# A hybrid S5, pooling and SwiGLU block on eight cores: first loads in halves, a new order of the four programs, lambda's top level split over two engines

## The chip, the cores and the metric

One Trainium2 chip, 8 cores, which do not exchange anything: each core computes 64 of the 512 tokens and reads all weights itself. The metric is device time in microseconds of the slowest core, the median over runs. In this text TensorE is PE in the rows, VectorE DVE, ScalarE ACT, GpSimd POOL, and SyncE SP, which issues the DMAs.

## The reference, cut to what matters

```python
h = rms_norm(x, norm_mix)
proj = h @ w_in;  u = proj[..., :1024];  v = proj[..., 1024:]
# s5_mixer(u): 64 groups of 16 channels, 64 complex states each
lam_bar = exp(lam * step);  b_bar = ((lam_bar - 1) / lam) * b
states = scan(s[t] = lam_bar * s[t-1] + b_bar @ u[t])       # over all tokens
y = real(c @ states) + d_skip * u;  g = gelu(y)
y_ssm = g * sigmoid(g @ w_glu + b_glu)
# pool_mixer(v): 4 groups, trailing windows 2/4/8/16, mean minus token
y_pool = (pooled @ w_pool + b_pool) * pool_scale
x = x + concat([y_ssm, y_pool]) @ w_out
x = x + (silu(n(x) @ w_gate) * (n(x) @ w_up)) @ w_down       # n: rms_norm, norm_ffn
out = rms_norm(x, norm_final)
```

Everything is float32: x is 512 x 2048, w_in 2048 x 2048, w_gate and w_up 2048 x 5632, w_down 5632 x 2048.

## The kernel before, in words

**Tiles and stream.** All weights are laid out as 1 MB tiles of 128 x 2048 numbers. `tile_stream` lists 173 tiles in the order in which they are loaded: 41 before the feed-forward part (8 `u`, 8 `v`, 4 `rows` of x, 1 `pool`, 4 `glu`, 16 `out`) and 132 in it (`gate`, `up`, `down`). `RAW_SLOT` gives each tile one of 20 slots in SBUF. Slots 0 to 3 are free from the start. Slots 6 to 13 lie where the normalized x is kept (H_hi, H_lo, 16 blocks of 128 channels), and slot 14 where w_hi is; they come free one after the other as the last four u tiles, u(1,0) to u(1,3), are used. Slots 4, 5 and 15 to 19 hold state-space tables until later.

**SyncE** issues every DMA in program order: `load(n)` (line 450) waits for the tile that had the slot before, and for the region where that is its first use, and then issues. What stands behind a waiting load waits too.

**u.** The state of a core depends on all tokens in front of its own, so u is computed for all 512 tokens; v only for the core's own 64 and a halo of 16. For accuracy a weight w is split into w_hi (a rounded copy, by ScalarE, `hi(c)`, half a tile at a time, three buffers) and w_lo = w - w_hi (VectorE, `lo(c)`), and x into H_hi and H_lo (`x_hi`, `x_lo`). A u tile u(half, q) is 16 blocks of 3 matmuls (lines 1408 to 1410): 4 blocks of 128 channels by 4 blocks of 128 tokens.

**Pooling first.** v is linear in x, so the kernel pools x (`xp`, line 1302: 16 matmuls on the tokens near the core's own, 80 rows, each two records in the trace), ScalarE copies the result from PSUM into XP (line 557), and the v tiles are multiplied with XP (line 1279). `xp` fills four banks and then waits for the copies.

**State space.** VectorE builds, in four rounds of 8 pairs of groups, a table of powers of lambda (`lam`, lines 722 to 758): it doubles the table seven times, each time by two products and a sum; the seventh time in two halves. TensorE turns it (`lamTr`, `lamTi`, line 1310), multiplies it with U (`Z`, line 1346), the u of the tokens in front, and computes b.u of the own tokens (`bu`, line 1331). VectorE then rotates (`rot`), adds the state in front (`front`) and scans the own tokens (`own`); `C` (line 1355) is the output product. U is copied from PSUM by ScalarE (line 535), scaled by each token's 1/rms, for which the sums of squares of the four `rows` tiles (line 563) are needed.

**Order.** Each engine's order is written out by hand. TensorE goes through `PE_FIRST`: the 8 u tiles, out 8 to 15, glu, out 0 to 7, then the rest; `place(tile, block, job)` hangs small jobs behind a block of a u tile or a row of another.

Of the kernel before, what the change touches and what calls it, by code (L numbers as in the profile page):

```python
# [1573 lines left out]
```

## Time and profile before

| | us |
|---|---|
| three runs | 643.09, 647.45, 650.27; median 647.45 |
| the profiled run, its time | 644.58 |
| its span, slowest core (2) | 643.0 |
| spans of the other cores | 632.6 to 639.2 |
| TensorE busy, VectorE busy, ScalarE busy | 495.5, 192.0, 91.1 |
| DMA: 190.80 MB | 297 GB/s over the span |

The page's 40 slices show in tenths how busy each engine and the DMA were, 16.1 us a slice. The chain of waits follows the end backwards: 39% of the span is the DMA queue of SyncE (the engine stands at an issue since the queue is full), 36% TensorE, 13% waiting for a DMA to land, 6% VectorE. A line's group shows busy time, mean duration and idle time in front. "Releaser" is what ended a wait.

### The profile page before, as it was taken

The numbers are of one execution on the slowest core, as the hardware profiler recorded it, in microseconds if no ns is written. First come the engines' busy times: TensorE is split into PE (matmuls) and PEld (weight loads), VectorE is DVE, ScalarE is ACT, GpSimd is POOL, SyncE is SP. The second block draws the span as 40 slices with busy tenths as digits, with TensorE's granted clock in tenths as the row PEclk, the third lists the DMA queues.
The fourth block names the chain that finished last, engine by engine and source line by source line (L and its number), as shares of the span: only waits on it lengthen the run. The fifth ranks groups of instructions, "written<-read, shape, count | busy, mean of one in ns | idle before, by whom it ended". The sixth has DMA issues, their size and how long they took to land.

```text
span 643.0 us, 8233 instructions; the slowest of 8 cores (632.6 to 643.0 us)
## 1 busy us (share of the span) xinstructions
PE 495.5 (77%) x3154; PEld 298.0 (46%) x3154; DVE 192.0 (30%) x453; ACT 91.1 (14%) x149; POOL 3.8 (1%) x7
## 2 busy tenths in 40 slices
PE   0899997999989539999997777776666666767663
PEld 0666776788754423664543342433333232433421
DVE  3876886688888740200000000000000000000001
ACT  3742364111221001200000000000000000000002
POOL 0010000000000000000000000000000000000000
PEclk9999997997989859988888888888999999898997
DMA  8968965065699999999999999999999999999981
GB/s 244 339 247 289 336 202 173 2 208 184 209 308 314 330 345 320 328 341 341 347 346 339 326 343 341 348 345 323 342 342 344 345 342 328 344 341 341 346 288 47
DMA packets 26646, 190.80 MB, mean 297 GB/s; under 512 B 2976, under 2 KB 2976, under 8 KB 3744
## 3 DMA queue, kind: packets, MB, share of 16 engines
q1 hardware_dynamic: 26608, 190.28, 87.9%
q8 instruction: 26, 0.43, 0.3%
q14 instruction: 12, 0.10, 0.1%
HBM read 189.74 MB, written 0.52 MB: 296 GB/s over the span
## 4 chain that ended last, share of the span: by engine, by line
SPq 39%; PE 36%; DMA 13%; DVE 6%; issue 3%; ACT 2%; DVEq 0%; ACTq 0%
SPq L450 39%; PE ps L1256 14%; DMA raw<-weights 12%; PE ps L1408 4%; PE ps L1409 4%; PE ps L1410 4%; PE ps L1331 3%; PE ps L1302 2%; PE ps L1346 2%; PE ps L1279 2%; DMA near<-x_near 1%; PE ps L1310 1%; ACT U L535 1%; DVE lam L758 1%; DVE lam L733 1%
## 5 line engine op out<-in xcount | busy, mean ns | idle before, releaser
L1256 PE MATMUL ps<-raw,H 128*64 128x256 f32 x1408 | 185.7, 417 | 59.3 <-DMA raw<-weights 59.3
L1256 PEld LDWEIGHTS ps<-raw,H 128*64 128x64 f32 x1408 | 116.4, 148 | 132.2 <-issue 92.1
L1256 PE MATMUL ps<-raw,F 128*64 128x512 f32 x352 | 92.7, 652 | 32.4 <-DMA raw<-weights 32.2
L1156 DVE SCALAR_TENSOR_TENSOR fr<-ps,fin,sl 128x256 f32<-128x256 f32 x11 | 5.3, 484 | 343.4 <-PE ps L1256 343.4
L1256 PEld LDWEIGHTS ps<-raw,F 128*64 128x64 f32 x352 | 26.4, 144 | 85.6 <-issue 85.2
L1408 PE MATMUL ps<-w_hi,H_hi 128*128 128x512 f32 x128 | 53.7, 419 | 0.0
L1409 PE MATMUL ps<-w_lo,H_hi 128*128 128x512 f32 x128 | 51.4, 401 | 0.0
L1410 PE MATMUL ps<-w_hi,H_lo 128*128 128x512 f32 x128 | 51.0, 398 | 0.0
L635 ACT COPY F<-ps 128x256 f32<-128x256 f32 x11 | 4.1, 372 | 182.6 <-PE ps L1264 182.6
L1408 PEld LDWEIGHTS ps<-w_hi,H_hi 128*128 128x128 f32 x128 | 25.1, 196 | 7.8 <-issue 2.3
L1302 PE MATMUL ps<-pms,near 80*128 80x256 f32 x32 | 14.0, 638 | 18.4 <-ACT pms L552 18.4
L628 ACT ACTIVATE sl<-ps,fin 128x256 f32<-128x256 f32 x11 | 5.2, 473 | 157.6 <-PE ps L1256 157.5
L1410 PEld LDWEIGHTS ps<-w_hi,H_lo 128*128 128x128 f32 x128 | 24.9, 194 | 5.5
L1409 PEld LDWEIGHTS ps<-w_lo,H_hi 128*128 128x128 f32 x128 | 25.1, 196 | 4.8
L498 ACT CAST w_hi<-raw 128x1024 fp32r<-128x1024 f32 x16 | 16.4, 1045 | 43.2 <-PE ps L1410 27.1
L841 DVE TENSOR_TENSOR w_lo<-raw,w_hi 128x1024 fp32r<-128x1024 f32 x16 | 19.4, 1224 | 9.1 <-ACT w_hi L498 7.9
L1302 PEld LDWEIGHTS ps<-pms,near 80*128 80x128 f32 x32 | 10.6, 335 | 21.1 <-issue 18.4
L1331 PE MATMUL ps<-u_ownT,bb 32*128 32x64 f32 x128 | 18.9, 291 | 1.3
L1331 PEld LDWEIGHTS ps<-u_ownT,bb 32*128 32x128 f32 x128 | 16.9, 202 | 5.3 <-issue 5.3
L1256 PE MATMUL ps<-raw,pmx 128*64 128x512 f32 x64 | 17.0, 680 | 1.4 <-ACT U L535 1.4
L1279 PE MATMUL ps<-raw,XP 128*64 128x256 f32 x128 | 15.4, 384 | 1.5 <-DMA raw<-weights 1.5
L1256 PE MATMUL ps<-raw,u_ownT 128*64 128x512 f32 x64 | 14.2, 595 | 1.1 <-DVE u_ownT L1128 1.1
(164 smaller groups left out, 352.9 us busy)
## 6 DMA issues: line engine op xcount, KB each, us to landing
raw<-weights SPq DMA_DIRECT2D x169, 1024.0 KB, 33.0
xs<-xT SPq DMA_DIRECT2D x4, 1024.0 KB, 14.7
raw<-x_rows SPq DMA_DIRECT2D x4, 1024.0 KB, 10.2
bb<-blocks SPq DMA_DIRECT2D x1, 1536.0 KB, 13.8
near<-x_near SPq DMA_DIRECT2D x1, 640.0 KB, 7.1
c_in<-c_in SPq DMA_DIRECT2D x1, 512.0 KB, 11.4
res_row<-x_own SPq DMA_DIRECT2D x1, 512.0 KB, 12.9
gfin<-norm_final SPq DMA_DIRECT2D x2, 256.0 KB, 13.6
```

The lines of the kernel that those rows point to most:

```text
L450: sp.dma_start(raw[slot][:, :], src).then_inc(raw_full[slot], 16)
L498: nc.scalar.copy(w_hi[c % 3][:, :], raw[RAW_SLOT[n]][:, cols]).then_inc(hi_done, 1)
L535: nc.scalar.activation(U[rows, U_INDEX[b], :], ps[rows, b, :], ACT.Copy, scale=rtok[rows, b:b + 1]) \
L841: nc.vector.tensor_tensor(w_lo[slot][:, cols], raw[slot][:, cols], w_hi[c % 3][:, :].bitcast(f32), sub) \
L1256: ins = mm(ps[OWN * h:OWN * h + OWN, bank, at_:at_ + n], stationary, moving[:, n * h:n * h + n], start=first, stop=last)
L1279: ins = mm(ps[OWN * h:OWN * h + OWN, 4, 256 * half:256 * half + 256], XP[:, kt, OWN * (2 * half + h):OWN * (2 * half + h) + OWN], raw[RAW_ ...
L1302: ins = mm(ps[:, 4 + k // 2 % 4, 256 * (k % 2):256 * (k % 2) + 256], near[:, P * k:P * k + P], pms[:, :], start=True, stop=True)
L1331: ins = mm(ps[:, 6 + c, OWN * k:OWN * k + OWN], bb[rows, o + P * n:o + P * n + P], u_ownT[rows, n, :], start=True, stop=True)
L1346: ins = mm(ps[64 * q:64 * q + 64, 4 + c, 64 * k:64 * k + 64], lamT[:, c, k, 64 * q:64 * q + 64], U[:, :, col:col + GCH], start=True, stop= ...
L1408: mm(o, H_hi[:, kt, ts_], w, start=kt == 0, stop=False)
L1409: mm(o, H_hi[:, kt, ts_], wl, start=False, stop=False)
L1410: ins = mm(o, H_lo[:, kt, ts_], w, start=False, stop=kt == KT - 1)
```

## The change

Five things are edited.

1. The first u tile and the first quarter of x are loaded in halves, half of each right behind x_near, with semaphores of their own. `x_hi` and `x_lo` take ranges of blocks. TensorE starts with u and pools x behind block 7 of u(0,0).
2. Tile stream, slots, the order of the `rows` tiles and the orders on ScalarE, VectorE, SyncE and the places on TensorE are new. `PE_FIRST` is the same.
3. The seventh doubling of each lambda table is no longer two products and a sum on VectorE: ScalarE makes one product per pair (`lam_scaled`, 8 small activations), VectorE adds the other with 16 fused steps (`lam end`), at a later place in its program.
4. TensorE starts with eight 128x512 float32 matmuls of the constants into an unused bank.
5. ScalarE runs an activation on a one-column scratch where a function of another table set comes next (Sqrt at the start, Sigmoid, Sqrt, Silu, Sqrt), so that the set is loaded there.

```diff
 
-    t = [("u", 0, 0), ("rows", 3, 0), ("u", 0, 1), ("v", 0, 0), ("v", 0, 1), ("v", 0, 2), ("v", 0, 3), ("v", 1, 0),
-         ("rows", 2, 0), ("v", 1, 1), ("v", 1, 2), ("u", 0, 2), ("v", 1, 3), ("rows", 1, 0), ("pool", 0, 0),
-         ("u", 0, 3), ("rows", 0, 0), ("u", 1, 0), ("u", 1, 1), ("u", 1, 2), ("u", 1, 3), ("out", 8, 0),
-         ("glu", 0, 0), ("out", 9, 0), ("out", 10, 0), ("glu", 1, 0), ("out", 0, 0), ("out", 11, 0), ("out", 12, 0),
-         ("out", 1, 0), ("out", 13, 0), ("out", 14, 0), ("out", 15, 0), ("out", 2, 0), ("glu", 0, 1), ("out", 3, 0),
-         ("glu", 1, 1), ("out", 4, 0), ("out", 5, 0), ("out", 6, 0), ("out", 7, 0)]
+    t = [("u", 0, 0), ("u", 0, 1), ("rows", 3, 0), ("v", 0, 0), ("v", 0, 1), ("v", 0, 2), ("v", 0, 3), ("v", 1, 0),
+         ("v", 1, 1), ("v", 1, 2), ("v", 1, 3), ("u", 0, 2), ("rows", 0, 0), ("u", 0, 3), ("pool", 0, 0),
+         ("rows", 1, 0), ("rows", 2, 0), ("out", 0, 0), ("u", 1, 0), ("u", 1, 1), ("u", 1, 2), ("glu", 0, 0),
+         ("out", 1, 0), ("out", 8, 0), ("u", 1, 3), ("glu", 1, 0), ("out", 9, 0), ("glu", 0, 1), ("glu", 1, 1),
+         ("out", 2, 0), ("out", 3, 0), ("out", 10, 0), ("out", 11, 0), ("out", 12, 0), ("out", 13, 0), ("out", 4, 0),
+         ("out", 14, 0), ("out", 15, 0), ("out", 5, 0), ("out", 6, 0), ("out", 7, 0)]
...
-RAW_SLOT = [4, 9, 5, 0, 1, 2, 3, 0, 1, 2, 3, 0, 1, 2, 3, 1, 2, 2, 3, 0, 1, 2, 6, 10, 3, 7, 11, 0, 8, 12, 1, 9, 13, 2, 14, 10,
-            3, 0, 1, 8, 9, 13, 4, 6, 7, 18, 19, 15, 16, 5, 17, 14, 3, 11, 12, 2, 10]
+RAW_SLOT = [4, 5, 9, 0, 1, 2, 3, 0, 1, 2, 3, 0, 1, 2, 3, 1, 3, 1, 0, 3, 2, 0, 6, 10, 3, 7, 11, 2, 8, 12, 3, 9, 13, 14, 10, 11,
+            9, 13, 14, 10, 4, 9, 13, 18, 19, 0, 7, 15, 16, 5, 17, 2, 8, 1, 6, 12, 3, 11]
...
-ROW_ORDER = [3, 2, 1, 0]
+ROW_ORDER = [3, 0, 1, 2]
```


The slots and the stream are tables of numbers; the places and the orders are these:

```diff
-        place(AT["u", 0, 0], -1, ("xp", 0))
-        place(AT["u", 0, 0], 3, ("v", 0))
-        place(AT["u", 0, 0], 7, ("v", 1))
+        place(AT["u", 0, 0], 7, ("xp", 0))
+        place(AT["u", 0, 0], 11, ("v", 0))
+        place(AT["u", 0, 0], 11, ("v", 1))
         place(AT["u", 0, 0], 11, ("v", 2))
-        place(AT["u", 0, 0], 11, ("v", 3))
+        place(AT["u", 0, 0], 15, ("v", 3))
         place(AT["u", 0, 0], 15, ("v", 4))
         place(AT["u", 0, 1], 3, ("v", 5))
-        place(AT["u", 0, 1], 7, ("v", 6))
+        place(AT["u", 0, 1], 3, ("v", 6))
...
+        place(AT["u", 0, 1], 11, ("PLt", 0))
+        place(AT["u", 0, 2], 3, ("pool", 0))
+        place(AT["u", 0, 2], 11, ("lamTr", 0))
+        place(AT["u", 0, 2], 15, ("lamTi", 0))
         place(AT["u", 0, 3], 15, ("jpool", 0))
-        place(AT["u", 0, 3], 15, ("lamTr", 1))
-        place(AT["u", 0, 3], 15, ("Z", 0))
-        place(AT["u", 0, 3], 15, ("lamTi", 1))
-        place(AT["u", 1, 0], 3, ("ut", 0))
+        place(AT["u", 1, 0], 3, ("Z", 0))
+        place(AT["u", 1, 0], 3, ("lamTr", 1))
+        place(AT["u", 1, 0], 3, ("lamTi", 1))
+        place(AT["u", 1, 0], 7, ("ut", 0))
...
-        place(AT["u", 1, 1], 15, ("Z", 1))
+        place(AT["u", 1, 2], 3, ("Z", 1))
+        place(AT["u", 1, 2], 7, ("lamTr", 2))
+        place(AT["u", 1, 2], 15, ("lamTi", 2))
...
         place(AT["u", 1, 3], 3, ("C", 0))
-        place(AT["u", 1, 3], 15, ("lamTr", 2))
         place(AT["u", 1, 3], 15, ("C", 1))
-        place(AT["u", 1, 3], 15, ("lamTi", 2))
-        place(AT["out", 8, 0], 3, ("ut", 1))
-        place(AT["out", 8, 0], 3, ("Z", 2))
-        place_bu(2, *((AT["out", 9, 0], 3),) * 4)
-        place(AT["out", 13, 0], 3, ("lamTr", 3))
-        place(AT["out", 15, 0], 3, ("lamTi", 3))
-        place_bu(3, *((AT["glu", 0, 0], 3),) * 4)
-        place(AT["glu", 1, 0], 3, ("Z", 3))
+        place(AT["u", 1, 3], 15, ("ut", 1))
+        place_bu(2, *((AT["out", 8, 0], 3),) * 4)
+        place(AT["out", 10, 0], 3, ("Z", 2))
+        place(AT["out", 12, 0], 3, ("lamTr", 3))
+        place(AT["out", 13, 0], 3, ("lamTi", 3))
+        place_bu(3, *((AT["out", 15, 0], 3),) * 4)
+        place(AT["out", 15, 0], 3, ("Z", 3))
```


```diff
+            sp.dma_start(xs[:, 0:2, :], xT[0, :, 0:2]).then_inc(x_first, 16)
+            sp.dma_start(raw[RAW_SLOT[AT["u", 0, 0]]][:, 0:2 * NW], weights[0, :, 0:2 * NW]).then_inc(u_first, 16)
+            sp.dma_start(raw[RAW_SLOT[0]][:, 2 * NW:], weights[0, :, 2 * NW:]).then_inc(raw_full[RAW_SLOT[0]], 16)
+            sp.dma_start(xs[:, 2:4, :], xT[0, :, 2:4]).then_inc(x_full[0], 16)
+            for n in range(1, 3):
                 load(n)
             sp.dma_start(c_in[:, :, :, :], c_raw_in).then_inc(c_full, 16)
-            load(13)
+            load_x(1)
+            load(3)
+            load_x(2)
+            for n in range(4, 14):
+                load(n)
             load_x(3)
-            for n in range(14, 20):
+            for n in range(14, 17):
...
-            for n in range(20, 41):
+            for n in range(17, 41):
                 load(n)
```


```diff
+            def table_set(f):
+
+                nc.scalar.activation(scratch[:, :], scratch[:, :], f)
+
+            def lam_scaled(r):
+
+                act.wait_ge(lam_low, r + 1)
+                for k in range(RK):
+                    nc.scalar.activation(lam[:, :, k, 0:P // 2], lam[:, :, k, P // 2:P], ACT.Copy,
+                                         scale=lp[:, 6, 0, RK * r + k:RK * r + k + 1]).then_inc(lam_scl, 1)
...
+            act.wait_ge(scratch_rdy, 1)
+            table_set(ACT.Sqrt)
             small_act("near sq", 0)
+            x_hi(0, 1)
+            hi(0)
             small_act("near root", 0)
-            hi(0)
-            x_hi(0)
+            x_hi(1, 4)
+            small_act("trig", 0)
+            hi(1)
             small_act("pms", 0)
-            x_hi(1)
-            hi(1)
-            small_act("trig", 0)
+            hi(2)
+            hi(3)
+            x_hi(4, 8)
+            small_act("rows", 3)
             for r in range(8):
                 small_act("xp", r)
-            small_act("rows", 3)
-            hi(2)
-            x_hi(2)
-            hi(3)
-            small_act("rows", 2)
+            x_hi(8, 12)
             hi(4)
```


```diff
             settle()
-            for i in range(7):
+            for i in range(6):
                 for ks in lam_parts(i):
                     dst, t = lam_products(eng, step, tmp, r, i, ks)
                     settle()
                     last = eng.tensor_tensor(dst, dst, t, add)
-                    if ks.stop < RK or i < 6:
+                    if i < 5:
                         step(last)
                         settle()
-            last.then_inc(lam_rdy, 1)
+            last.then_inc(lam_low, 1)
...
+                elif kind == "lam end":
+                    for k in range(RK):
+                        dve.wait_ge(lam_scl, RK * r + k + 1)
+                        low, ks = slice(P // 2, P), slice(RK * r + k, RK * r + k + 1)
+                        for c in range(2):
+                            ins = nc.vector.scalar_tensor_tensor(
+                                out=lam[:, c, k, 0:P // 2], in0=lam[:, 1 - c, k, low], scalar=lps[:, 6, c, ks],
+                                in1=lam[:, c, k, 0:P // 2], op0=mult, op1=add)
+                    ins.then_inc(lam_rdy, 1)
                     dve.wait_ge(lam_rdy, r + 1)
```


```diff
             parameters_step()
+            parameters_until_phase()
             near_mean_square()
-            parameters_until_phase()
+            lo(0)
+            x_lo(0, 1)
             near_root()
-            lo(0)
-            x_lo(0)
-            x_lo(1)
+            x_lo(1, 4)
             lo(1)
             parameters_after_phase()
+            power_chain(nc.vector, step, settle)
+            x_lo(4, 8)
             lo(2)
-            power_chain(nc.vector, step, settle)
-            x_lo(2)
             small_dve("ph", 0)
             lo(3)
+            x_lo(8, 12)
             lo(4)
-            lo(5)
             small_dve("lam", 0)
-            x_lo(3)
-            lo(6)
             dve.wait_ge(c_full, 16)
             wait_tile(dve, V_DONE)
             output_products(nc.vector, step, settle)
             dve.wait_ge(c_prod, 1)
+            lo(5)
+            small_dve("lam end", 0)
+            lo(6)
+            x_lo(12, 16)
+            lo(7)
...
-            small_dve("skip", 1)
             small_dve("front", 1)
             lo(15)
+            small_dve("lam", 3)
+            small_dve("y", 0)
             small_dve("own", 1)
-            small_dve("y", 0)
             small_dve("ph", 2)
             small_dve("y", 1)
-            small_dve("lam", 3)
             small_dve("rot", 2)
-            small_dve("skip", 3)
+            small_dve("lam end", 3)
             small_dve("front", 2)
...
+            pe.wait_ge(cs_full, 16)
+            for _ in range(8):
+                mm(ps[:, 7, :], ident, cs[:, 0:NW], start=True, stop=True)
```


On **ScalarE**, at the start (near is x_near, the tokens for pooling; pms the scaled pooling matrix; raw_50 and raw_51 the first two u tiles, raw_55 rows 3). Before:

```order
L549 ACTIVATE stok<-vtok 80x1
L498 CAST w_hi_43<-raw_50 128x1024
L505 ACTIVATE H_hi<-xs,consts 128x512 x4
L552 ACTIVATE pms<-consts,rtok 80x256
L505 ACTIVATE H_hi<-xs,consts 128x512 x4
L498 CAST w_hi_44<-raw_50 128x1024
L541 ACTIVATE par<-par 128x32
L542 ACTIVATE par<-par 128x32
L557 ACTIVATE XP<-ps,consts 128x256 x16
L563 ACTIVATE raw_55,vtok<-raw_55 128x2048
L498 CAST w_hi_45<-raw_51 128x1024
```

Now:

```order
L530 ACTIVATE H_hi<-xs,consts 128x512
L520 CAST w_hi_43<-raw_50 128x1024
L574 ACTIVATE stok<-vtok 80x1
L530 ACTIVATE H_hi<-xs,consts 128x512 x3
L566 ACTIVATE par<-par 128x32
L567 ACTIVATE par<-par 128x32
L520 CAST w_hi_44<-raw_50 128x1024
L577 ACTIVATE pms<-consts,rtok 80x256
L520 CAST w_hi_45<-raw_51 128x1024
L520 CAST w_hi_43<-raw_51 128x1024
L530 ACTIVATE H_hi<-xs,consts 128x512 x4
L588 ACTIVATE raw_55,vtok<-raw_55 128x2048
L582 ACTIVATE XP<-ps,consts 128x256 x16
```

The second quarter of x (four H_hi blocks), two w_hi halves and the squares of rows 3 have moved from behind the XP copies to in front of them.

On **TensorE**, at the end of u(0,3) and the start of u(1,0) (pm_sb is the pooled mix, L1264/L1315 a transpose; lam the table being turned, U its partner in Z). Before:

```order
L1264 MATMUL ps<-consts,pm_sb 128x128 x4
L1310 MATMUL ps<-consts,lam 128x128 x8
L1346 MATMUL ps<-U,lamT 64x64 x32
L1310 MATMUL ps<-consts,lam 128x128 x8
L1408 MATMUL ps<-w_hi_45,H_hi 128x512
L1409 MATMUL ps<-w_lo_68,H_hi 128x512
L1410 MATMUL ps<-w_hi_45,H_lo 128x512
```

Now, from the same place,

```order
L1315 MATMUL ps<-consts,pm_sb 128x128 x4
L1462 MATMUL ps<-w_hi_45,H_hi 128x512
L1463 MATMUL ps<-w_lo_66,H_hi 128x512
L1464 MATMUL ps<-w_hi_45,H_lo 128x512
L1462 MATMUL ps<-w_hi_45,H_hi 128x512
```

and after those four blocks:

```order
L1464 MATMUL ps<-w_hi_45,H_lo 128x512
L1397 MATMUL ps<-U,lamT 64x64 x32
L1361 MATMUL ps<-consts,lam 128x128 x16
L1462 MATMUL ps<-w_hi_45,H_hi 128x512
```

Z and the lambda transposes are four u blocks later, and the two lambda transposes stand together.

On **SyncE**, at the place where u(1,3) has been used up (raw_47 was u(1,3) before, raw_49 now; both are followed by slots 9, 13 and others; raw_46 + k is slot k). Before, from out 13 on:

```order
L450 DMA raw_47<-weights 128x2048
L450 DMA raw_55<-weights 128x2048
L450 DMA raw_59<-weights 128x2048
L450 DMA raw_48<-weights 128x2048
L450 DMA raw_60<-weights 128x2048
L450 DMA raw_56<-weights 128x2048
L450 DMA raw_49<-weights 128x2048
L450 DMA raw_46<-weights 128x2048
```

Now, from out 3 on:

```order
L456 DMA raw_49<-weights 128x2048
L456 DMA raw_55<-weights 128x2048
L456 DMA raw_59<-weights 128x2048
L456 DMA raw_60<-weights 128x2048
L456 DMA raw_56<-weights 128x2048
L456 DMA raw_57<-weights 128x2048
L456 DMA raw_55<-weights 128x2048
L456 DMA raw_59<-weights 128x2048
```

Before, the fourth of these (raw_48, slot 2) takes the slot of out 8; now the fourth (raw_60, slot 14) hangs on u(1,3) like the three in front of it.

## Rows read from the trace of the kernel before

**Rows 1.** GB/s that the DMA moved, 40 slices, from the page

```profile
GB/s 244 339 247 289 336 202 173 2 208 184 209 308 314 330 345 320 328 341 341 347 346 339 326 343 341 348 345 323 342 342 344 345 342 328 344 341 341 346 288 47
```

**Rows 2.** Stretches: length; PE, PEld, DVE, ACT, POOL busy; clock; DMA; GB/s

```profile
0.00:90.00 90.00, 69.53 (x344) 51.33 (x345) 62.13 (x188) 39.81 (x60) 2.01 (x5) 1.00 0.84 277
90.00:190.00 100.00, 91.83 (x654) 74.95 (x653) 80.20 (x168) 27.80 (x40) 0.52 (x1) 0.91 0.58 182
200.00:631.00 431.00, 321.60 (x2114) 166.94 (x2110) 37.77 (x76) 19.85 (x42) 0.00 (x0) 0.89 0.98 334
18.00:31.00 13.00, 12.61 (x30) 10.04 (x31) 11.31 (x36) 10.19 (x22) 0.00 (x0) 1.00 0.99 345
```

**Rows 3.** Chain of waits, 600 to 632: start us, us, what

```profile
600.49 30.93 DMA raw<-weights
```

**Rows 4.** SyncE over time (start us, us, what, count); landing of L450

```profile
161.96 1.28 SPq L450 DMA_DIRECT2D raw<-weights  x3
...
173.73 1.37 SPq L450 DMA_DIRECT2D raw<-weights  x3
...
180.44 17.12 SPq L450 DMA_DIRECT2D raw<-weights  x5
...
DMA to landing us min/median/max: 6.0/11.2/31.7
```

**Rows 5.** Chain of waits at 18 us; TensorE in order of time, 35 us

```profile
18.39 13.99 PE ps L1302 x32
...
35.17 0.59 PE L1409 MATMUL ps<-w_lo,H_hi 128*128 128x512 f32 x1
35.59 0.40 PE L1410 MATMUL ps<-w_hi,H_lo 128*128 128x512 f32 x1
35.83 0.40 PE L1408 MATMUL ps<-w_hi,H_hi 128*128 128x512 f32 x1
```

**Rows 6.** ScalarE in order of time, 12 to 35 us

```profile
12.41 1.03 ACT L498 CAST w_hi<-raw 128x1024 fp32r<-128x1024 f32 x1
...
18.75 2.56 ACT L505 ACTIVATE H_hi<-xs,consts 128x512 fp32r<-128x512 f32 x4 [0.50 <-DMA xs<-xT]
...
23.81 3.00 ACT L557 ACTIVATE XP<-ps,consts 128x256 f32<-128x256 f32 x8
...
33.21 1.91 ACT L563 ACTIVATE raw<-raw 128x2048 f32<-128x2048 f32 x1
```

**Rows 7.** TensorE from 66 to 184; window 104:109 of cores 2 and 0

```profile
65.98 0.87 PE L1279 MATMUL ps<-raw,XP 128*64 128x256 f32 x6 [1.54 <-DMA raw<-weights]
...
104.79 3.68 PE L1346 MATMUL ps<-U,lamT 128*64 128x64 f32 x64 [3.22 <-ACT U L535]
...
109.94 1.94 PE L1310 MATMUL ps<-consts,lam 128*128 128x128 f32 x8 [1.48 <-ACT lamT L577]
...
173.49 1.04 PE L1310 MATMUL ps<-consts,lam 128*128 128x128 f32 x8
...
181.75 2.09 PE L1346 MATMUL ps<-U,lamT 128*64 128x64 f32 x64 [0.39 <-issue]
...
104.00:109.00 5.00, 3.68 (x64) 3.52 (x64) 3.19 (x3) 2.81 (x4) 0.00 (x0) 0.50 0.28 84
...
104.00:109.00 5.00, 3.53 (x71) 3.24 (x67) 2.79 (x7) 4.09 (x8) 0.00 (x0) 1.00 0.04 15
```

**Rows 8.** VectorE: top lambda step; groups by shape; 126.6 to 163.7

```profile
74.22 0.69 DVE L758 TENSOR_TENSOR lam<-lam,hT 128x512 f32<-128x512 f32 x1
...
L1156 DVE SCALAR_TENSOR_TENSOR fr<-ps,fin,sl 128x256 f32<-128x256 f32 x11 | 5.3, 484 | 343.4 <-PE ps L1256 343.4
...
L741 DVE SCALAR_TENSOR_TENSOR powers<-powers 128x64 f32<-128x64 f32 x8 | 1.8, 224 | 0.9 <-DVE powers L744 0.2
...
126.60:163.70 37.10, 36.65 (x216) 30.95 (x216) 33.12 (x60) 4.71 (x5) 0.00 (x0) 0.91 0.53 171
```

**Rows 9.** ScalarE in order of time, after the last weights

```profile
636.23 1.28 ACT L715 ACT_TABLE_LOAD   x1 [1.07 <-DVE fin L1239]
```

More of the change, by code:

```diff
@@ L178, in emit @@
     y_sb = keep("y_sb", [2, OWN])
+    scratch = keep("scratch", [1])
     gain, gffn = cs[:, C_GAIN:C_GAIN + KT], cs[:, C_GFFN:C_GFFN + KT]
@@ L246, in emit @@
         out_stored = sem("out_stored")
+        x_first = sem("x_first_two_blocks_full")
+        u_first = sem("u_first_half_tile_full")
+        scratch_rdy = sem("act_scratch_cleared")
+        lam_low = sem("lam_table_lower_half_ready")
+        lam_scl = sem("lam_pair_scaled")
         h_hi = sem("x_hi_done")
@@ L351, in emit @@
         place(AT["glu", 0, 1], 3, ("jglu", 0))
-        place(AT["out", 0, 0], 3, ("jglu", 1))
+        place(AT["out", 1, 0], 3, ("jglu", 1))
         place(AT["out", 7, 0], 3, ("jres", 0), ("jres", 1))
@@ L490, in _ @@
         def _(act):
+            def table_set(f):
[5 more added lines that the diff above has]
+                                         scale=lp[:, 6, 0, RK * r + k:RK * r + k + 1]).then_inc(lam_scl, 1)
             def hi(c):
                 n = U_TILES[c // 2]
-                act.wait_ge(raw_full[RAW_SLOT[n]], 16 * RAW_USE[n])
+                if c:
+                    act.wait_ge(raw_full[RAW_SLOT[n]], 16 * RAW_USE[n])
+                else:
+                    act.wait_ge(u_first, 16)
                 if c > 2:
@@ L498, in hi, with x_hi @@
                 nc.scalar.copy(w_hi[c % 3][:, :], raw[RAW_SLOT[n]][:, cols]).then_inc(hi_done, 1)
-            def x_hi(q):
-                act.wait_ge(x_full[q], 16)
-                if q == 3:
-                    wait_tile(act, BEFORE_H3)
-                for k in range(4 * q, 4 * q + 4):
+            def x_hi(first, end):
+                for k in range(first, end):
+                    if k < 2:
+                        act.wait_ge(x_first, 16)
+                    elif k % 4 == 0 or k == 2:
+                        act.wait_ge(x_full[k // 4], 16)
+                    if k == 12:
+                        wait_tile(act, BEFORE_H3)
                     nc.scalar.activation(H_hi[:, k, :], xs[:, k, :], ACT.Copy, scale=gain[:, k:k + 1]).then_inc(h_hi, 1)
@@ L656, in _ @@
             small_act("v", 0)
-            small_act("rows", 1)
-            x_hi(3)
+            small_act("rows", 0)
             small_act("pl", 0)
             hi(6)
+            x_hi(12, 16)
+            lam_scaled(0)
+            small_act("rows", 1)
             hi(7)
-            small_act("rows", 0)
+            small_act("rows", 2)
             small_act("lamTr", 0)
+            small_act("lamTi", 0)
+            small_act("root", 0)
+            small_act("pm", 0)
+            small_act("cf", 0)
             hi(8)
-            small_act("root", 0)
-            small_act("cf", 0)
-            small_act("lamTi", 0)
-            small_act("pm", 0)
+            lam_scaled(1)
             u_rows(0)
+            u_own_rows(0)
             hi(9)
@@ L677, in _ @@
             hi(11)
+            lam_scaled(2)
+            rho(0)
             hi(12)
             hi(13)
-            rho(1)
             hi(14)
             hi(15)
+            rho(1)
+            small_act("lamTr", 2)
+            lam_scaled(3)
+            small_act("lamTi", 2)
+            u_own_rows(1)
+            u_rows(1)
             small_act("gelu", 0)
-            u_own_rows(1)
-            small_act("lamTr", 2)
-            u_rows(1)
-            small_act("lamTi", 2)
             small_act("ut", 1)
@@ L695, in _ @@
             small_act("gelu", 3)
+            table_set(ACT.Sigmoid)
             small_act("gl", 0)
@@ L699, in _ @@
             small_act("sg", 1)
+            table_set(ACT.Sqrt)
             small_act("rsq", 0)
@@ L702, in _ @@
             small_act("root2", 0)
+            table_set(ACT.Silu)
             for i in range(FB):
@@ L705, in _ @@
                 small_act("F", i)
+            table_set(ACT.Sqrt)
             for b in range(2):
@@ L803, in _ @@
         def _(gp):
+            nc.gpsimd.memset(scratch[:, :], 1.0).then_inc(scratch_rdy, 1)
             gp.wait_ge(xp_done, 8)
@@ L842, in lo, with x_lo @@
                     .then_inc(lo_done, 1)
-            def x_lo(q):
-                for k in range(4 * q, 4 * q + 4):
+            def x_lo(first, end):
+                for k in range(first, end):
                     dve.wait_ge(h_hi, k + 1)
@@ L1183, in _ @@
             dve.wait_ge(c_prod, 1)
+            lo(5)
[3 more added lines that the diff above has]
+            lo(7)
             token_mean()
-            lo(7)
             small_dve("lam", 1)
             token_rstd()
+            lo(8)
             small_dve("pmx", 0)
             step(nc.vector.memset(rho_t[:, :, 0:1], 0.0))
-            lo(8)
+            small_dve("lam end", 1)
             lo(9)
@@ L1193, in _ @@
             small_dve("lam", 2)
+            small_dve("skip", 0)
+            lo(11)
+            small_dve("skip", 1)
             small_dve("rot", 0)
-            lo(11)
+            small_dve("lam end", 2)
             small_dve("front", 0)
@@ L1217, in _ @@
             small_dve("front", 3)
+            small_dve("skip", 2)
+            small_dve("skip", 3)
+            small_dve("y", 2)
             small_dve("own", 3)
-            small_dve("y", 2)
             small_dve("y", 3)
```

17 lines of the change are left out of this document (1 added, 16 removed).

## The prediction

> **What bounds the kernel now.** I read the 40 slices first. The DMA moves about 340 GB/s from slice 14 on; before that it has holes, the deepest in slices 6 to 10, counted from 0 [rows 1]. So the last two thirds are paced by the weight stream, and what is lost is lost early. The windows put numbers on it: 277 GB/s over the first 90 us, 182 over the next 100, 334 from 200 to 631 [rows 2]. Against 334, the first stretch loses 90 x (1 - 277/334) = 15 us of transfer and the second 100 x (1 - 182/334) = 45 us. The chain of waits agrees: its last link before the final tiles is one weight transfer issued at 600.49 that lands 30.93 later, at 631.4, behind a full queue [rows 3]. Then 11.6 us of tail follow to 643.0.
>
> So the end is: the moment from which the queue never runs dry, plus the bytes left. Which moment? The queue issues in program order, each tile waiting for its slot. Until TensorE has read the second half of the u tiles, slots 6 to 14 hold H. The issues come in bursts of three, at 161.96 and 173.73 when u(1,2) and u(1,3) are used up, and then a run of five from 180.44 [rows 4]. Call the last burst's time T13, 173.7. It starts with tile 30 of 0 to 172, so 143 tiles and 1 MB of small loads remain. One 1.05 MB tile at 334 GB/s takes 3.14 us. A transfer into an empty queue lands after 6.0 us at best [rows 4], so 173.7 + 6.0 + 143 x 3.14 = 628.7; it was 631.4, so some 2.7 us of idling or latency lie after T13. Everything the change does must reach the end through T13, through that 2.7, or through the tail.
>
> T13 is TensorE's: it is busy 91.8 of the 100 us from 90 to 190 [rows 2]. TensorE's first work is at 18.39, the pooling of x, 14 us [rows 5]. There and in the first u matmuls one 512-column step takes 0.43 us; later it takes 0.23 [rows 5]. That is 1.2 and 2.4 GHz: the granted clock has no entry before 35 us (windows there read 1.00), but the spacing shows the lower level up to 35.6.
>
> **The change, step by step** (times of core 2; its run took 644.58, 2.9 under the median 647.45).
>
> 1. *Start.* u_first (half a tile) and x_first come third and fourth in the queue; the bytes up to them are what had landed with the first u tile, before ACT's cast of it began at 12.41 [rows 6]. A table load of 1.28 us, like the one in [rows 9], stood before near's squares and now runs while near is on its way; the squares end near 10.7, H_hi block 0 at 11.4, the cast at 12.5. VectorE now does all parameters before near's mean, about 12.9; one w_lo and one H_lo block, about 1.2 and 0.7, bring TensorE's first u matmul to 14.8. The eight warm-up matmuls start at 4.6; one 256-column f32 one took two records of 0.43, so a 512-column one costs 1.7 at the lower clock, 0.85 at the upper. All eight: 6.8 to 13.7, ending between 11.4 and 18.3. u starts at 14.8 or at 18.3.
> 2. *Pooling x, behind eight u blocks.* 24 u matmuls take 5.6 to 10.2, so pooling begins between 20.4 and 28.5. It fills four PSUM banks and then needs ACT's copies, and those now stand behind the second x quarter's H_hi and the squares of rows 3. That quarter has 6.8 MB ahead of and with it; 4.14 MB had landed by 18.7 [rows 6], and 2.65 MB more at 345 GB/s [rows 2] are 7.7 us: 26.4. Then 2.6 of H_hi, 1.9 + 0.2 of squares [rows 6]: first copy from 31.0, first bank free at 31.9. TensorE stalls 3 to 8 us there. The rest of pooling ends at 38.7 at the lower clock or, ACT-paced at 3.00 for eight copies [rows 6], at 35.3 at the upper. Now 36 u matmuls are done at 43 or at 38; before, the same work would have stood at 36.7 + 24 x 0.23 = 42.3. **Term: 0** (ends -2 and +5). The low end is the nearer one: an idle time of 3.2 us had the granted clock at 0.50 in 104 to 109 [rows 7], and pooling did not raise it in 13.4 us [rows 5].
> 3. *v, u(0,1) to u(0,3).* Same matmuls. A wait for a v tile, 1.54 us [rows 7], goes as v(1,3) is loaded four places earlier; against that, transposing lambda's imaginary table waits for ACT, which has rows 2 in front (1 us), and b.u follows its transposed u with no matmul between (0.5). **Term: 0.**
> 4. *End of u(0,3).* Before: 3.2 us waiting for U, because the token rstd sat behind the whole second lambda table, then Z, then 1.5 more, then lambda imaginary [rows 7]. Now the mixing's transposes (0.6) are all that lies between; u(1,0) starts as ACT empties each bank, and Z comes after four blocks. About 1.6 of 4.7 us remain. **Term: -3.**
> 5. *Clock there.* Z took 3.68 at the lower clock against 2.09 at the upper; lambda imaginary 1.94 against 1.04 [rows 7]; twelve u matmuls 4.2 against 2.9. With u matmuls on both sides I take it as up: 1.6 + 0.9 + 1.2. **Term: -3.7** (0 to -3.7).
> 6. *Third lambda pair* moves from behind T13 to before it: 2 x 1.04 [rows 7]. **Term: +2.1.**
> 7. *b.u 1 and Z 1* no longer touch, u blocks lie between: at most the 1.6 of Z and some u. **Term: -1** (0 to -2.5).
> 8. *Top lambda level.* Six VectorE steps of 0.69 at 0.79 spacing, 4.4 us [rows 8], become sixteen 128x64 steps; the nearest row has 0.224 for that shape [rows 8], so 3.6; lower end 16 at its spacing of about 0.15, 2.4; upper end the 0.48 of a 128x256 step read from PSUM: 7.7. ACT gets eight small copies, at most 0.375 each: 3.0. From the first b.u to the last w_lo VectorE had 37.1 us, busy 33.1 [rows 8], and TensorE wanted that w_lo some 4 us later; the stretch grows by 3 to 8, while TensorE's grows by step 6's 2. **Term: 0**, end +3.
> 9. *After T13.* Four tiles instead of three are issued at once, and none waits for out 8 as tile 33 did. In exchange TensorE waits for own states 1, which now lie behind the fourth lambda table (6.7 us): out 8 comes 5 to 7 us after T13, as before. Counting on, each later slot comes free at least 3 us before the stream needs it. **Term: -2** of the 2.7 (0 to -2.7).
> 10. *Other table loads.* The Sqrt load of 1.28 in the tail [rows 9] now runs while the last weights arrive. **Term: -1.3.** The Sigmoid and Silu ones lie beside the stream: 0.
>
> Step 10 by the Trainium skill: "ScalarE: Activation LUTs", section "What ACT_TABLE_LOAD costs", gives 1.28 us for the load, which the trace has too, and as much again for a drain in front of it, 2.66 together. By that rule the term would be -2.7; ACT had been idle before this load [rows 9], so the drain has nothing to wait for.
>
> The sum for T13 is -5.6; with steps 9 and 10, **-8.9 us**: 635.7 for the profiled run, 638.5 for a median like 647.45.
>
> Step 2 by the skill: "TensorE: Matmul & The Clock Gate", section "What's actually happening", has the clock rise soon after matmuls start and fall when TensorE idles. The second half agrees with core 2 between 104 and 109. The first does not fit pooling x, 80 rows at 0.43 for 13.4 us. By the rule the warm-up would get the clock up and u would start at 14.8; the copies from 31.0 stay what decides.
>
> **Rivals.**
> - *The clock survives the stall.* If the warm-up matmuls do not raise it, u starts at 18.3, raises it itself (it did within 4 us) and pooling stalls for 3 us only; 3.2 us of idle time did not cost core 0 its clock [rows 7]. T13 gains 5 more: -13.5, 634. For: the first u matmuls did raise it. Against: core 2 lost it after 3.2 us. 0.20.
> - *The gain is eaten between 60 and 160.* VectorE was busy 80 of the 100 us from 90 to 190 [rows 2]. With lambda steps at their upper end (8), and ACT standing in front of the lambda copies with a w_hi or U copy behind it, 3 to 5 us return; also u(1,0) is loaded behind the blocks and out 0. Then -4: 643.5. If the change did nothing for T13 at all, the tail's 1.3 is left: 646. Together 0.26.
> - *Slower.* Pooling restarts at the lower clock and the clock does not come back in the mixture of u and v matmuls that follows, where before it rose on twelve u matmuls in a row. Place: from 39 us to the end of u(0,1), 60 u matmuls at +0.20 and eight v tiles at +1.9: +27, less 9: 18 slower, 665. It is slower by 1% from 15.4 of those 27 us on: all eight v tiles at the lower clock give that. Against: u matmuls outnumber v and raised it in 3.8 us. With a lesser form of it (+8): 0.09.
> - Forecast: 0.45.
>
> **Numbers.** A measurement of this kernel tells 1%, 6.5 us, from no change. Of the forecast's 0.45 a tenth lies short of 6.5. Faster: 0.41 + 0.20 = 0.61; same: 0.04 + 0.26 = 0.30; slower: 0.09. Range: low end all bounds good, 5 + 1.5 + 0.7 + 0.6 beyond -8.9 and a little run spread, 629; high end above the eaten case, 648.
>
> **What would show it.** TensorE: u at 14.8 to 18.3, an idle time inside the pooling ended by ACT's XP copy at about 32; U waits at the end of u(0,3) under 2 us; Z at 2.1, not 3.7. SyncE: bursts at u(1,1), (1,2), (1,3) about 5.6 us sooner, the last of four tiles. GB/s at 334 or more without a hole after it. No table load after the last weights. It is wrong if the burst after u(1,3) comes at 170 or later, or if GB/s dips after it.

## The result: 0.85% slower, and the profile after

| | before | after |
|---|---|---|
| runs | 20 | 20 |
| median, us | 646.38 | 650.06 |
| lowest and highest, us | 641.17, 651.6 | 646.33, 663.98 |
| ratio after / before | | 1.0085, 95% interval 1.0064 to 1.0105 |
| profiled run, its time, us | 644.58 | 651.68 |
| its span, slowest core, us | 643.0 (core 2) | 650.2 (core 3) |
| spans of the other cores, us | 632.6 to 639.2 | 642.8 to 647.8 |

The forecast was 638.5 with a range from 629 to 648. The kernel became slower: by the ratio 0.0085 x 646.4 = 5.5 us, by the two medians 3.7 us. The ratio is taken over the executions in the fast state alone, so it is not the quotient of the medians over all twenty, 1.0057. Its interval excludes no change, but 0.85% is less than the 1% that was set as "no change" beforehand. The time lies above the range.

The page of the changed kernel (share of busy time with counts, the granted clock and the GB/s in 40 slices of 16.3 us, and the shares of the chain of waits):

```profile
PE 502.8 (77%) x3170; PEld 300.9 (46%) x3170; DVE 188.3 (29%) x493; ACT 101.3 (16%) x186; POOL 3.9 (1%) x8
...
PEclk9879999788958856888888889999999999999998
...
GB/s 232 336 209 307 303 266 156 2 175 214 195 250 280 328 345 347 310 337 345 338 347 336 331 342 342 346 339 334 339 345 342 339 327 332 347 341 346 344 294 53
...
SPq 42%; PE 24%; DMA 18%; DVE 10%; issue 4%; ACT 2%; DVEq 0%; ACTq 0%
```

The shape is that of [rows 1]: a stream at about 340 GB/s from slice 13 or 14 on, and holes ahead of it. Slice 7 is still empty, and slices 8 to 11 hold on average 209 GB/s, against 227 before. The windows say the same (columns: window, length; PE, PEld, DVE, ACT and POOL busy; clock; DMA share; GB/s):

```profile
0.00:90.00 90.00, 72.46 (x343) 50.87 (x344) 59.79 (x190) 40.91 (x66) 2.11 (x6) 0.91 0.86 272
90.00:190.00 100.00, 93.92 (x583) 74.07 (x581) 76.36 (x191) 35.95 (x68) 0.52 (x1) 0.87 0.51 169
200.00:631.00 431.00, 317.44 (x2176) 166.93 (x2174) 43.45 (x96) 22.07 (x47) 0.00 (x0) 0.91 0.99 337
```

Against [rows 2] the stream from 200 us on is not slower: 337 against 334 GB/s. From 90 to 190 us 169 GB/s were moved instead of 182, while TensorE was busy 93.9 us instead of 91.8. The count of its records, 583 against 654, says little: 64 of the difference are the small matmuls of Z 2, which ran at 181.75 before [rows 7] and now come at 200.65, behind this window. The first sign of trouble is the granted clock of the window, 0.87 where it was 0.91.

The profiled slowest core is 2 before and 3 after, so I read the same moments on all eight cores of either profiled run and took the medians (us; the last column is the change from row to row, that is, what each stretch gave or took):

| moment, median of 8 cores | before | after | later by | this stretch |
|---|---|---|---|---|
| first u matmul | 31.7 | 16.7 | -15.0 | |
| pooling of x ends | 32.2 | 40.3 | +8.1 | |
| u(0,0) ends | 52.3 | 52.6 | +0.3 | +0.3 |
| u(0,1) ends | 73.0 | 73.8 | +0.8 | +0.5 |
| u(0,2) ends | 88.9 | 91.3 | +2.4 | +1.6 |
| u(0,3) ends | 99.8 | 103.5 | +3.7 | +1.3 |
| u(1,0) starts | 110.2 | 104.6 | -5.6 | -9.3 |
| u(1,0) ends | 127.7 | 134.4 | +6.7 | +12.3 |
| u(1,1) ends | 138.6 | 145.3 | +6.7 | 0.0 |
| u(1,2) ends | 159.4 | 165.8 | +6.4 | -0.3 |
| u(1,3) ends (T13) | 171.2 | 178.4 | +7.2 | +0.8 |
| last weights land | 625.9 | 635.7 | +9.8 | +2.6 |
| end of the span | 637.5 | 646.1 | +8.6 | -1.2 |

These two executions lie 8.6 us apart in the median core, which is more than the timed runs do: the one before is 1.8 us under its median, the one after 1.6 over. The table tells where the difference sits; its size is good to some 3 to 5 us, no better. Between 45 and 180 us TensorE stood at its lower clock for 11.9 us before and for 19.0 us after, the median of the eight cores. Ahead of 45 us the records cannot be compared: before, they begin only at 33.1 to 36.5 us.

### The profile page after: what moved, and what is told of

It reads as the page before. It is cut to its first block, busy times and chain, and to the rows that moved or that the text cites. A ratio compares the mean times of both kernels' runs of the same rounds, so it can differ in the third digit from the quotient of the medians.

```text
span 650.2 us, 8369 instructions; the slowest of 8 cores (642.8 to 650.2 us)
## 1 busy us (share of the span) xinstructions
PE 502.8 (77%) x3170; PEld 300.9 (46%) x3170; DVE 188.3 (29%) x493; ACT 101.3 (16%) x186; POOL 3.9 (1%) x8
## 4 chain that ended last, share of the span: by engine, by line
SPq 42%; PE 24%; DMA 18%; DVE 10%; issue 4%; ACT 2%; DVEq 0%; ACTq 0%
SPq L456 41%; DMA raw<-weights 14%; PE ps L1307 10%; DMA xs<-xT 3%; PE ps L1382 3%; PE ps L1330 2%; PE ps L1462 2%; DVE hT L863 1%; PE ps L1463 1%; PE ps L1464 1%; DVE ZZ L863 1%; PE ps L1353 1%; DVE ZZ L1098 1%; DVE hA L863 1%; DVE ZT L863 1%
## 5 line engine op out<-in xcount | busy, mean ns | idle before, releaser
L1307 PE MATMUL ps<-raw,H 128*64 128x256 f32 x1408 | 179.4, 407 | 65.4 <-DMA raw<-weights 65.4
L1307 PEld LDWEIGHTS ps<-raw,H 128*64 128x64 f32 x1408 | 113.2, 145 | 134.6 <-issue 94.5
L1307 PE MATMUL ps<-raw,F 128*64 128x512 f32 x352 | 88.9, 629 | 35.5 <-DMA raw<-weights 35.4
L1307 PEld LDWEIGHTS ps<-raw,F 128*64 128x64 f32 x352 | 25.9, 141 | 86.5 <-issue 85.9
L1462 PE MATMUL ps<-w_hi,H_hi 128*128 128x512 f32 x128 | 55.6, 435 | 3.3 <-DVE H_lo L884 2.4
L1382 PE MATMUL ps<-u_ownT,bb 32*128 32x64 f32 x128 | 23.1, 335 | 2.2 <-ACT u_ownT L615 0.9
L1382 PEld LDWEIGHTS ps<-u_ownT,bb 32*128 32x128 f32 x128 | 20.9, 243 | 7.9 <-issue 7.9
L878 DVE TENSOR_TENSOR w_lo<-raw,w_hi 128x1024 fp32r<-128x1024 f32 x16 | 19.5, 1225 | 16.7 <-ACT w_hi L520 15.2
L1307 PE MATMUL ps<-raw,pmx 128*64 128x512 f32 x64 | 18.6, 721 | 0.3 <-DMA raw<-weights 0.3
L1307 PE MATMUL ps<-raw,u_ownT 128*64 128x512 f32 x64 | 17.6, 715 | 0.0
L1353 PE MATMUL ps<-pms,near 80*128 80x256 f32 x32 | 10.8, 510 | 7.9 <-ACT XP L582 7.9
L1406 PE MATMUL ps<-SS,cf 128*32 128x64 f32 x128 | 3.2, 246 | 14.1 <-DVE SS L1107 13.8
```

What stands on the lines that cost most here:

```text
L878: nc.vector.tensor_tensor(w_lo[slot][:, cols], raw[slot][:, cols], w_hi[c % 3][:, :].bitcast(f32), sub) \
L1307: ins = mm(ps[OWN * h:OWN * h + OWN, bank, at_:at_ + n], stationary, moving[:, n * h:n * h + n], start=first, stop=last)
L1353: ins = mm(ps[:, 4 + k // 2 % 4, 256 * (k % 2):256 * (k % 2) + 256], near[:, P * k:P * k + P], pms[:, :], start=True, stop=True)
L1382: ins = mm(ps[:, 6 + c, OWN * k:OWN * k + OWN], bb[rows, o + P * n:o + P * n + P], u_ownT[rows, n, :], start=True, stop=True)
L1462: mm(o, H_hi[:, kt, ts_], w, start=kt == 0, stop=False)
```

## The experiments

None was run on the chip. All that follows is read from the two traces, and no cause below has been shown by a kernel that undoes one part. Seven kernels would have told the parts apart; they were not tried, and what each would have decided stays open:

- The transposes of the own u put back behind block 3 of u(1,0), so that four u blocks stand between them and b.u 0 again, all else as changed. If the reading below holds, the lower clock from 118 us on goes, and T13 comes some 6 us sooner (an estimate, the 6.1 us measured below). If it stays, what sets it lies earlier, in the order of Z and the lambda transposes.
- The changed kernel without the eight warm-up matmuls. The first u matmuls would be slower; by the reading below nothing after 44 us would move.
- The XP copies ahead of the H_hi casts and the squares on ScalarE. By the reading below the 7.9 us of idle time inside the pooling would shrink, and the tiles behind would move up with it.
- The pooling of block 0's pool tile one block later. It tells the 2.7 us wait at 78 us from the rest of the +3.7 by the end of u(0,3).
- b.u 2 behind out 9 instead of ahead of it: it tells whether the 2.9 us by which one tile comes late after T13 (below) are that order or the lower clock.
- The third lambda pair back behind T13: step 6 alone.
- The top lambda level on VectorE as before: step 8 alone.

## Why the prediction was wrong, step by step

**Step 1, the start: right.** The warm-up matmuls and the first u matmuls on TensorE in order of time (start us, us, engine, line, operation, tiles, count, and in brackets the idle time before and what ended it):

```profile
4.49 8.79 PE L1441 MATMUL ps<-consts 128*128 128x512 f32 x16 [4.49 <-DMA consts<-small]
15.70 0.47 PE L1462 MATMUL ps<-w_hi,H_hi 128*128 128x512 f32 x1 [2.42 <-DVE H_lo L884]
16.00 0.40 PE L1463 MATMUL ps<-w_lo,H_hi 128*128 128x512 f32 x1
```

They end at 13.28, u starts at 15.70 (14.8 to 18.3 was said), and its spacing is 0.23 to 0.30 from the start: the upper level, 2.4 GHz. That holds on five of the eight cores. On cores 0, 2 and 4 the granted clock fell again at 16.6 to 17.2 us, around the end of a wait of 2.7 to 3.3 us for the first H_lo block (core 7 waited 3.5 us and kept it), and the first 8 to 14 u matmuls are 0.43 apart.

**Step 2, the stall in pooling x: right in place and cause, its size near the upper bound.** TensorE and then ScalarE, in order of time:

```profile
32.79 3.75 PE L1353 MATMUL ps<-pms,near 80*128 80x256 f32 x8 [7.94 <-ACT XP L582]
```

```profile
27.47 2.56 ACT L530 ACTIVATE H_hi<-xs,consts 128x512 fp32r<-128x512 f32 x4 [4.95 <-DMA xs<-xT]
29.94 1.89 ACT L588 ACTIVATE raw<-raw 128x2048 f32<-128x2048 f32 x1
...
31.83 3.94 ACT L582 ACTIVATE XP<-ps,consts 128x256 f32<-128x256 f32 x10
```

TensorE had filled its banks and waited 7.94 us for a copy that stood in ScalarE's row behind the H_hi casts and the squares. The casts themselves waited 4.95 us for the x quarter. The first copy came at 31.83 where 31.0 was worked out, and the stall is 4.3 to 8.1 us on the eight cores where 3 to 8 were said. Pooling then went on at the lower clock: what the warm-up had raised fell again in that stall, on every core, between 28.4 and 33.6 us, for 10 to 13.7 us. So u, which began 15 us sooner, ended u(0,0) at 52.6 instead of 52.3. The term was 0 and measured +0.3.

**Step 3, u(0,1) to u(0,3): missed by 3.4.** The term was 0. The largest piece of it is a wait for a tile from memory:

```profile
78.56 2.78 PE L1343 MATMUL ps<-raw,PL 128*64 128x256 f32 x16 [2.70 <-DMA raw<-weights]
```

The pool tile's matmuls stand at a place in u(0,2) that TensorE reaches before the tile has landed. I had looked for waits at the v tile and at the lambda transposes, and not followed this one through the queue. All eight cores wait there, for 1.7 to 3.6 us; the wait for a v tile, 0.9 to 3.1 us before, is gone as said. Behind the new wait the clock fell on cores 1, 3, 4 and 7, at 79.6 to 81.4 us, and stayed low for 3.4 us. The rest was not taken apart.

**Steps 4 and 5, the end of u(0,3) and the clock there: the step that failed most.** The two terms were -3 and -3.7. What they name did happen. TensorE at the end of u(0,3) in the changed kernel:

```profile
104.64 0.47 PE L1462 MATMUL ps<-w_hi,H_hi 128*128 128x512 f32 x1 [0.60 <-ACT U L560]
...
108.07 2.09 PE L1397 MATMUL ps<-U,lamT 128*64 128x64 f32 x64
...
112.60 1.06 PE L1361 MATMUL ps<-consts,lam 128*128 128x128 f32 x8 [1.42 <-ACT lamT L602]
...
118.32 1.07 PE L1382 MATMUL ps<-u_ownT,bb 32*128 32x64 f32 x8 [0.88 <-ACT u_ownT L615]
```

Before, TensorE waited 3.22 us for U, then did Z in 3.68 and the lambda transposes in 1.94 at the lower clock [rows 7]. Now it waits 0.60, Z takes 2.09, and the transposes 1.06. The median core starts u(1,0) 5.6 us sooner than before although u(0,3) ended 3.7 later. But the same cores end u(1,0) 6.7 us later. From the end of u(0,3) to the end of u(1,0) it was 27.9 us and is 30.9: +3.0, where the two terms said -6.7.

The windows from 104 us on show what happened next (changed kernel, core 3; then core 0; then the kernel before, core 2, whose b.u 0 falls into the same window):

```profile
104.00:118.00 14.00, 11.16 (x113) 8.87 (x112) 9.91 (x37) 7.46 (x13) 0.00 (x0) 1.00 0.21 77
...
119.00:134.00 15.00, 15.00 (x49) 11.61 (x49) 8.23 (x17) 2.94 (x9) 0.00 (x0) 0.55 0.00 1
```

```profile
119.00:134.00 15.00, 14.86 (x48) 11.60 (x49) 6.80 (x13) 3.67 (x10) 0.00 (x0) 0.52 0.01 1
```

```profile
119.00:134.00 15.00, 15.00 (x78) 11.83 (x77) 10.86 (x16) 2.10 (x2) 0.00 (x0) 1.00 0.10 33
```

The granted clock is 0.55 and 0.52 of full, the lower of its two levels for most of the window, where it had been 1.00 just before, and TensorE is busy 15.00 of 15.00 us. It does 49 records where the kernel before did 78, but these are not the same mixture (21 u matmuls of 49, 46 of 78). The same work can be followed instead: b.u 0 in its four groups, with three u matmuls behind each of the first three and twelve behind the last. Its first matmul and the first one behind it stand here, before (core 2):

```profile
119.62 1.10 PE L1331 MATMUL ps<-u_ownT,bb 32*128 32x64 f32 x8
...
129.28 0.39 PE L1408 MATMUL ps<-w_hi,H_hi 128*128 128x512 f32 x1
```

In the changed kernel (core 3) it begins at 118.32, shown above, and the first one behind it is this:

```profile
134.09 0.44 PE L1462 MATMUL ps<-w_hi,H_hi 128*128 128x512 f32 x1
```

That is 9.66 us before, on every one of the eight cores, and 15.77 after, 14.3 to 17.2 on the eight, with 15.8 in the middle: 6.1 us are lost here. All eight cores fall at 118.1 to 122.4 us, 0.4 to 2.9 us after their b.u 0 has begun, and stay down for 10 to 17 us; before, none did so there. The work itself reads alike: b.u 0, eight matmuls at a time, with three u matmuls between. The changed kernel and then the kernel before, TensorE in order of time:

```profile
120.22 1.71 PE L1382 MATMUL ps<-u_ownT,bb 32*128 32x64 f32 x8
...
123.44 1.97 PE L1382 MATMUL ps<-u_ownT,bb 32*128 32x64 f32 x8
...
126.91 1.97 PE L1382 MATMUL ps<-u_ownT,bb 32*128 32x64 f32 x8
```

```profile
121.54 1.10 PE L1331 MATMUL ps<-u_ownT,bb 32*128 32x64 f32 x8
...
123.46 1.10 PE L1331 MATMUL ps<-u_ownT,bb 32*128 32x64 f32 x8
...
125.38 1.10 PE L1331 MATMUL ps<-u_ownT,bb 32*128 32x64 f32 x8
```

The groups begin 1.92 us apart before, and 3.22 and 3.47 apart after, with the same work in between. So this interleaving does not by itself bring the lower clock: before, it ran at the upper one. What differs is what stands ahead of it. It is tempting to say that the change gathered small matmuls and waits into one stretch. The trace before speaks against that. On its core 0, which kept the upper clock up to 139.6 us, the 14 us ahead of b.u 0 hold Z, a group of lambda transposes, the own transposes and longer waits, and TensorE is busy 9.74 of the 14 us where the changed kernel has 11.16 of 14 (TensorE in order of time, then the window):

```profile
103.59 2.09 PE L1346 MATMUL ps<-U,lamT 128*64 128x64 f32 x64 [3.16 <-ACT U L535]
107.15 1.06 PE L1310 MATMUL ps<-consts,lam 128*128 128x128 f32 x8 [1.47 <-ACT lamT L577]
...
110.89 1.10 PE L1316 MATMUL ps<-consts,U_own 64*128 64x64 f32 x8
...
114.87 1.10 PE L1331 MATMUL ps<-u_ownT,bb 32*128 32x64 f32 x8
...
100.80:114.80 14.00, 9.74 (x104) 8.12 (x104) 10.13 (x26) 7.99 (x13) 0.00 (x0) 1.00 0.19 70
```

Cores 5 and 6 read like it. What is left is the order right ahead of b.u 0. Before, twelve u matmuls, 3 us, stand between the own transposes (L1316) and b.u 0, and there is no wait. In the changed kernel nothing stands between them, and b.u 0 waits 0.88 us for ScalarE's copy of the transposes:

```profile
116.34 1.10 PE L1367 MATMUL ps<-consts,U_own 64*128 64x64 f32 x8
```

So from 116.34 to 119.32, own transposes, wait and first group of b.u 0, no u matmul runs; before, the longest such stretch there is 1.1 us. Step 3 had named this place, "b.u follows its transposed u with no matmul between (0.5)", and had priced the wait but not the clock. That the clock fell in answer to this order is a reading. It rests on eight cores that fall at the same place in one execution, and no kernel with the transposes moved back was run, so the cause stays open; the loss of 6.1 us at the lower clock is measured.

The Trainium skill ("TensorE: Matmul & The Clock Gate", section "What's actually happening") has the granted clock follow how busy TensorE has been recently. The wait of 0.88 us ahead of 118 us agrees with that; the 14 us ahead of b.u 0, busier than before on core 0 and yet followed by a fall, do not. That TensorE then stayed at the lower level for 10 us and more, while its row says busy without a break, is not what I would have taken from it; the end comes in a run of u matmuls, at 134.09 on core 3.

Of the 9.7 us between -6.7 and +3.0, that is 6.1. The waits left are 0.60 + 1.42 + 0.88 and a smaller one of 0.27, 3.2 us where step 4 left 1.6: another 1.6. The last 2.0 belong to step 5, which was priced on core 2, where Z had run at the lower clock. Only five of the eight cores had fallen there. The three that had not took 25.9 to 26.3 us from the end of u(0,3) to the end of u(1,0), the median of the moments 27.9, so some 1.7 us could be won in the median core and not 3.7.

**Steps 6 to 8, from u(1,0) to T13: about right, in part by luck.** The three terms sum to +1.1, and it was +0.5. The lambda work of the top level, by group (busy us, mean ns of one, idle time before):

```profile
L1139 DVE SCALAR_TENSOR_TENSOR lam<-lam,powers_signed 128x64 f32<-128x64 f32 x64 | 12.9, 280 | 0.3 <-DVE ZZ L863 0.3
...
L507 ACT ACTIVATE lam<-lam,powers 128x128 f32<-128x128 f32 x32 | 9.8, 388 | 14.1 <-DVE lam L794 14.1
```

Four rounds of 16 steps and 8 copies: 12.9/4 = 3.2 us on VectorE where 3.6 was taken, and 9.8/4 = 2.5 on ScalarE where at most 3.0 was. A step took 280 ns where 224 had been assumed from a row of the same shape [rows 8]; successive steps overlap, so the sixteen still cost less than forecast. No term held the clock: it was low on all eight cores for 6.8 us between 139 and 153 us before, and after for 3.4 us on seven of them, from 148 to 157 us. That gave some 1.7 us back (an estimate, half of the 3.4), without which the stretch would have come out longer than forecast.

**Step 9, after T13: missed, +2.6 for -2.** The term had little to take. Its 2.7 us are what lay between 628.7 and 631.4, but the sum for 628.7 has 143 tiles and leaves out the 1 MB of small loads that the prediction names beside them, 3.1 us at 334 GB/s. The burst came at 179.18 on core 3, with four tiles, as said, against 173.73 [rows 4]. TensorE behind it:

```profile
181.19 0.69 PE L1406 MATMUL ps<-SS,cf 128*32 128x64 f32 x32 [2.10 <-DVE SS L1107]
181.81 1.84 PE L1367 MATMUL ps<-consts,U_own 64*128 64x64 f32 x8
183.58 3.68 PE L1307 MATMUL ps<-raw,pmx 128*64 128x512 f32 x8
187.19 8.22 PE L1382 MATMUL ps<-u_ownT,bb 32*128 32x64 f32 x32
```

SyncE, and the window of this stretch, then a window of the kernel before (core 2) behind its T13:

```profile
187.35 12.09 SPq L456 DMA_DIRECT2D raw<-weights  x2
```

```profile
182.00:199.00 17.00, 16.55 (x58) 10.53 (x59) 11.81 (x22) 2.88 (x5) 0.00 (x0) 0.50 0.94 305
```

```profile
176.00:192.00 16.00, 13.78 (x132) 9.75 (x134) 13.87 (x31) 4.18 (x8) 0.00 (x0) 0.91 0.98 303
```

The clock is 0.50 for the whole 17 us (10 to 17 us on the eight cores). The first tile that reads out 8 takes 3.68 us where it took 1.94, and b.u 2 takes 8.2 where it took about 5.6 before, and out 9 stands behind it. So one slot comes free at 187.35 and the next only 11.8 us later, at 199.1. "Counting on, each later slot comes free at least 3 us before the stream needs it" was counted at the upper clock. The tiles of these two issues landed at 199.93 and 204.55, 4.6 us apart where the stream puts 3.1 between two. But the window moved 305 GB/s, no less than the 303 of before, and the delay does not last. Landings of single tiles, counted from 0 in the stream, in us after the end of u(1,3) on the same core (median of 8 cores):

| tile | before | after | later by |
|---|---|---|---|
| 34 | 19.1 | 18.8 | -0.3 |
| 35 | 22.1 | 25.0 | +2.9 |
| 44 | 55.9 | 56.7 | +0.8 |
| 60 | 107.9 | 108.5 | +0.6 |
| 100 | 231.8 | 232.9 | +1.1 |
| 132 | 330.2 | 332.8 | +2.6 |
| 172, the last | 454.0 | 455.7 | +1.7 |

Tile 35 comes 2.9 us late, and by tile 60 all but 0.6 is made up. What is late at the end (1.7 by this count, 2.6 by the medians of the moments) has come in between tiles 60 and 132, long after out 9. The cores of one run differ by more than that: from T13 to the last tile they took 452.5 to 457.8 us before and 451.2 to 460.7 after. So the late slot explains some 0.6 of the +2.6. The cause of the rest is not known; it may be no more than a difference between two executions. The chain of waits ends as before:

```profile
607.68 32.15 DMA raw<-weights
```

The last weights of that core land at 639.83.

**Step 10, the tail: right.** -1.3 was said and the median core has -1.2. Rows after the last weights (VectorE, then ScalarE):

```profile
644.40 0.16 DVE L1290 TENSOR_SCALAR fin<-ps 128x1 f32<-128x1 f32 x1 [1.70 <-PE ps L1519]
```

```profile
644.65 0.20 ACT L751 ACTIVATE fin<-fin 128x1 f32<-128x1 f32 x1 [1.08 <-DVE fin L1290]
```

No table load stands between them, where one of 1.28 us did [rows 9]. The price with the drain, from the Trainium skill's "ScalarE: Activation LUTs", section "What ACT_TABLE_LOAD costs", would have made it -2.7. The trace before has the load alone, with ScalarE idle for 1.07 us in front of it [rows 9], and taking it out gave 1.2.

**The rivals.** None of the three is what happened. "The gain is eaten between 60 and 160" had the place, but its mechanism was VectorE and ScalarE; the lambda work cost what was said. "Slower" had the mechanism, a clock that stays down while TensorE works, but at 39 us to the end of u(0,1), where it was up again by 44.5 at the latest. The time of "the clock survives" is mis-added, -8.9 and 5 more are -13.9 and not -13.5; nothing rests on it. By the prediction's own sign it was wrong: the burst after u(1,3) came at 179.18, where 170 or later was to say so. The sum by the table: 3.7 (steps 2 and 3), 9.7 (steps 4 and 5), -0.6 (6 to 8), 4.6 (9) and 0.1 (10) make 17.5, from the forecast's -8.9 to the +8.6 of these two executions. The largest piece, 9.7, is steps 4 and 5: the prediction let TensorE keep the upper clock through u(1,0), and it lost 6.1 us there at the lower one. Of the 4.6 after T13, 2 are a gain that was not there to be had, and most of the other 2.6 came in later in the stream.

## What to carry to other kernels

When matmuls are moved, price them at the clock of the stretch they land in, and price their neighbours again too. Step 5 counted the clock for the moved matmuls, and on one core; the loss stood in the ones behind, on all eight. A start that is 15 us sooner brings nothing when the next step waits in another engine's row: the copy that frees the banks has to be costed where it stands in the order, which worked here to within 1 us. When a small job loses the matmuls that stood ahead of it and waits for a copy instead, as b.u 0 did, the wait is not the whole price. And before one late slot of a stream is blamed for the end, follow the landings on: tile 35 came 2.9 us late here, tile 60 only 0.6. An engine's row in one window is read with its mixture: a count of records compares only like work.
